# Prefix stage of a hybrid decoder block: another order of weight chunks, side work, state products and v

## What was changed

GpSimd sends the first weight chunk alone once the first quarter of the prefix input has landed, and the others after the third; before, all went after the second. The v tiles of the core's own tokens (ticks 46 to 53) now come ahead of all keys. ScalarE and VectorE do a tick's side work ahead of the tick's evacuation or convolution. VectorE's part of a state chunk moves to the tick after its transposes, its product to three ticks after them (from two) and the copy of a finished group to the fourth (from the third), with four buffers in place of three; the fourth is the memory of `rsq[0]`, free by then. Groups 1 to 3 start at ticks 26, 36 and 46 (from 25, 35 and 44), and the gains and multiplies of the last two quarters move some three ticks back.

```diff
--- before.py
+++ after.py
@@ -266,8 +266,9 @@
         dtv_p = A.lo_alloc([128, 5, NT, 32], F32)
         rsq = [A.lo_alloc([128, 256], F32) for _ in range(2)]
         rsc = A.lo_alloc([128, 3, NT], F32)
-        xw_p = [A.lo_alloc([128, 512], BF16) for _ in range(3)]
-        Btok_p = [A.lo_alloc([128, 128], BF16) for _ in range(3)]
+        NS1 = 4
+        xw_p = [A.lo_alloc([128, 512], BF16) for _ in range(NS1 - 1)] + [rsq[0].bitcast(BF16)]
+        Btok_p = [A.lo_alloc([128, 128], BF16) for _ in range(NS1)]
         assert A.lo <= A.hi, (A.lo, A.hi)
         A.lo = LO_A
 
@@ -428,20 +429,20 @@
         conv_m_units = [(blk, tg) for blk in conv_m_blocks for tg in range(NG)]
 
         PT_DENSE = ([("x", n) for n in range(8)] + [("dt",)] + [("x", n) for n in range(8, 20 * NG)] + [("h", b) for b in range(20, 24)] + [("vp",)]
-                    + [("k", "p", u) for u in range(2)] + [("k", "k", u) for u in range(2 * NG)] + [("v", ti) for ti in range(NT)] + [("q", "q", u) for u in range(8 * NG)])
+                    + [("v", ti) for ti in range(NT)] + [("k", "p", u) for u in range(2)] + [("k", "k", u) for u in range(2 * NG)] + [("q", "q", u) for u in range(8 * NG)])
         TICKS = len(PT_DENSE)
         x_tick = {n: t for t in range(TICKS) for n in [PT_DENSE[t][1] if PT_DENSE[t][0] == "x" else None] if n is not None}
         DT_TICK = 8
         S1_TICK = {}
-        for g, t0 in enumerate((16, 25, 35, 44)):
+        for g, t0 in enumerate((16, 26, 36, 46)):
             for c in range(NT):
                 S1_TICK[t0 + c] = (g, c)
         MN_ROWS = {10 + 2 * ti: ti for ti in range(NT)}
         MN_ROOT = 25
         MN_DIAG = 26
         MN_WIDE = 28
-        MN_GAIN = {13: (0, 0), 17: (0, 1), 21: (1, 0), 23: (1, 1), 35: (2, 0), 36: (2, 1), 39: (3, 0), 40: (3, 1)}
-        MN_MUL = {30: (0, 0), 31: (0, 1), 33: (1, 0), 34: (1, 1), 37: (2, 0), 38: (2, 1), 41: (3, 0), 42: (3, 1)}
+        MN_GAIN = {13: (0, 0), 17: (0, 1), 21: (1, 0), 23: (1, 1), 38: (2, 0), 39: (2, 1), 42: (3, 0), 43: (3, 1)}
+        MN_MUL = {29: (0, 0), 31: (0, 1), 33: (1, 0), 35: (1, 1), 40: (2, 0), 41: (2, 1), 44: (3, 0), 46: (3, 1)}
 
         CONV0 = {"p": 0, "m": 20}
         zunits = [(fb, tg) for fb in range(16) for tg in range(NG)]
@@ -601,7 +602,7 @@
                     g, c = s // NT, s % NT
                     bk = claim(stb, ("s1", g), "dve") if c == 0 else stb.bank(("s1", g))
                     e.wait_ge(s_aux_dve, aux.freed(("s1", s)))
-                    e.matmul(out=bk[:, 0:512], lhsT=Btok_p[s % 3], rhs=xw_p[s % 3], start=(c == 0), stop=(c == NT - 1)).then_inc(s_s1, 1)
+                    e.matmul(out=bk[:, 0:512], lhsT=Btok_p[s % NS1], rhs=xw_p[s % NS1], start=(c == 0), stop=(c == NT - 1)).then_inc(s_s1, 1)
 
                 def ssd_tokens(tag, c, XX, XB):
 
@@ -713,8 +714,8 @@
                                 i = tg * TPG + ti
                                 ins = e.matmul(out=bk[:, ti * 128:(ti + 1) * 128], lhsT=C("ones"), rhs=rsd[:, i, :], start=True, stop=True)
                             ins.then_inc(s_aux, 1)
-                    if t - 2 in S1_TICK:
-                        s1_state(S1_TICK[t - 2][0] * NT + S1_TICK[t - 2][1])
+                    if t - 3 in S1_TICK:
+                        s1_state(S1_TICK[t - 3][0] * NT + S1_TICK[t - 3][1])
                     if t in S1_TICK:
                         s1_tokens(S1_TICK[t][0] * NT + S1_TICK[t][1])
                 rot(open_rot[0], open_rot[1], MW)
@@ -982,6 +983,23 @@
                 open_conv = None
                 for t in range(TICKS):
                     d = PT_DENSE[t]
+                    if t in MN_ROWS:
+                        ti = MN_ROWS[t]
+                        e.wait_ge(s_xt[ti % 4], 16 * (ti // 4 + 1))
+                        e.activation(out=xt[ti % 4], in_=xt[ti % 4], func=AF.Square, accum_out=rsc[:, 0, ti:ti + 1]).then_inc(s_msq, 1)
+                    if t == MN_ROOT:
+                        e.wait_ge(s_msq, NT)
+                        e.activation(out=rsc[:, 1, :], in_=rsc[:, 0, :], func=AF.Sqrt, scale=1.0 / D, bias=C("epsn")).then_inc(s_msq, 1)
+                    if t == MN_WIDE + 1:
+                        for tg in range(NG):
+                            e.wait_ge(s_aux, aux.filled(("mrs", tg)))
+                            e.activation(out=rsm[:, tg * MW:(tg + 1) * MW], in_=aux.bank(("mrs", tg))[:, 0:MW], func=AF.Copy).then_inc(s_aux_act, 1)
+                    if t in MN_GAIN:
+                        q, half = MN_GAIN[t]
+                        e.wait_ge(s_xl[q], 32)
+                        for k in range(8 * half, 8 * half + 8):
+                            ins = e.activation(out=xq[q % 2][:, k, :], in_=xq[q % 2][:, k, :], func=AF.Copy, scale=C("gmix", k, k + 1))
+                        ins.then_inc(s_mxg, 1)
                     if d[0] == "x":
                         evac("p", d[1], conv_p)
                     elif d[0] == "h":
@@ -1011,23 +1029,6 @@
                     if t == DT_TICK + 6:
                         e.wait_ge(s_dt1, 3)
                         e.activation(out=dtv_p[:, 4, :, :], in_=dtv_p[:, 4, :, :], func=AF.Exp).then_inc(s_dt2, 1)
-                    if t in MN_ROWS:
-                        ti = MN_ROWS[t]
-                        e.wait_ge(s_xt[ti % 4], 16 * (ti // 4 + 1))
-                        e.activation(out=xt[ti % 4], in_=xt[ti % 4], func=AF.Square, accum_out=rsc[:, 0, ti:ti + 1]).then_inc(s_msq, 1)
-                    if t == MN_ROOT:
-                        e.wait_ge(s_msq, NT)
-                        e.activation(out=rsc[:, 1, :], in_=rsc[:, 0, :], func=AF.Sqrt, scale=1.0 / D, bias=C("epsn")).then_inc(s_msq, 1)
-                    if t == MN_WIDE + 1:
-                        for tg in range(NG):
-                            e.wait_ge(s_aux, aux.filled(("mrs", tg)))
-                            e.activation(out=rsm[:, tg * MW:(tg + 1) * MW], in_=aux.bank(("mrs", tg))[:, 0:MW], func=AF.Copy).then_inc(s_aux_act, 1)
-                    if t in MN_GAIN:
-                        q, half = MN_GAIN[t]
-                        e.wait_ge(s_xl[q], 32)
-                        for k in range(8 * half, 8 * half + 8):
-                            ins = e.activation(out=xq[q % 2][:, k, :], in_=xq[q % 2][:, k, :], func=AF.Copy, scale=C("gmix", k, k + 1))
-                        ins.then_inc(s_mxg, 1)
                 e.wait_ge(s_mu, NQ)
                 for g in range(4):
                     e.wait_ge(s_st_dve, g + 1)
@@ -1304,6 +1305,30 @@
                 open_rope = None
                 for t in range(TICKS):
                     d = PT_DENSE[t]
+                    if t - 1 in S1_TICK:
+                        g, c = S1_TICK[t - 1]
+                        n = g * NT + c
+                        key = ("s1", n)
+                        bk = aux.bank(key)[:].bitcast(BF16)
+                        e.wait_ge(s_dt1, 4)
+                        e.wait_ge(s_aux, aux.filled(key))
+                        if n >= NS1:
+                            e.wait_ge(s_s1, n - NS1 + 1)
+                        e.tensor_tensor(out=xw_p[n % NS1].rearrange("p (h d) -> p h d", h=8), in0=bk[:, 0:512].rearrange("p (h d) -> p h d", h=8),
+                                        in1=bc(dtv_p[:, 4, c, g * 8:(g + 1) * 8].unsqueeze(2), [128, 8, 64]), op=ALU.mult)
+                        e.tensor_copy(out=Btok_p[n % NS1], in_=bk[:, 512:640]).then_inc(s_aux_dve, 1)
+                    if S1_TICK.get(t - 4, (0, 0))[1] == NT - 1:
+                        g = S1_TICK[t - 4][0]
+                        e.wait_ge(s_s1, NT * (g + 1))
+                        e.tensor_scalar(out=S32[:, g, :], in0=stb.bank(("s1", g))[:, 0:512], scalar1=C("flag"), scalar2=None, op0=ALU.mult).then_inc(s_st_dve, 1)
+                    if t in MN_MUL:
+                        q, half = MN_MUL[t]
+                        e.wait_ge(s_aux_act, aux.freed(("mrs", q * 256 // MW)))
+                        e.wait_ge(s_mxg, 2 * q + half + 1)
+                        ins = e.tensor_tensor(out=UT[:, 8 * half:8 * half + 8, q * 256:(q + 1) * 256], in0=xq[q % 2][:, 8 * half:8 * half + 8, :],
+                                              in1=bc(rsm[:, q * 256:(q + 1) * 256].unsqueeze(1), [128, 8, 256]), op=ALU.mult)
+                        if half == 1:
+                            ins.then_inc(s_mu, 1)
                     if d[0] == "x":
                         conv("p", d[1], conv_p)
                     if open_rope is not None:
@@ -1333,30 +1358,6 @@
                         e.wait_ge(s_msq, NT + 1)
                         chain(e.reciprocal(out=rsc[:, 2, :], in_=rsc[:, 1, :]))
                         e.tensor_tensor(out=rsd, in0=bc(C("ident").unsqueeze(1), [128, NT, 128]), in1=bc(rsc[:, 2, :].unsqueeze(2), [128, NT, 128]), op=ALU.mult).then_inc(s_mrd, 1)
-                    if t in MN_MUL:
-                        q, half = MN_MUL[t]
-                        e.wait_ge(s_aux_act, aux.freed(("mrs", q * 256 // MW)))
```

(25 more changed lines are left out.)

## The program it belongs to

```python
def rmsnorm(x, g, eps=NORM_EPS):
    xf = x.astype(jnp.float32)
    y = xf * lax.rsqrt(jnp.mean(xf * xf, axis=-1, keepdims=True) + eps)
    return (y * g.astype(jnp.float32)).astype(x.dtype)
...
        u = rmsnorm(h, g_mix[i])
        proj = u @ w_in[i]
        q, k, v, z, xbc, dt_raw, g_a, g_s = jnp.split(proj, offsets, axis=-1)

        q = apply_rope(q.astype(f32).reshape(b, s, ATTN_HEADS, HEAD_DIM), positions)
        k = apply_rope(k.astype(f32).reshape(b, s, KV_HEADS, HEAD_DIM), positions)
        v = v.astype(f32).reshape(b, s, KV_HEADS, HEAD_DIM)
        attn = sliding_window_sink_attention(q, k, v, sinks[i]).astype(x.dtype)
        out_a = attn @ w_attn_br[i]

        xbc = jax.nn.silu(causal_depthwise_conv(xbc, conv_w[i], conv_b[i])).astype(f32)
        xs, bm, cm = jnp.split(xbc, [D_INNER, D_INNER + SSM_GROUPS * D_STATE], axis=-1)
        xh = xs.reshape(b, s, SSM_HEADS, SSM_HEAD_DIM)
        dt = jax.nn.softplus(dt_raw.astype(f32) + dt_bias[i].astype(f32))
...
    states = jnp.einsum('bclgn,bcgel,bclgep->bcgepn', bc, decay_states, xd)
```

## Baseline

| | us |
|---|---|
| median of 3 runs | 2749.46 |
| lowest, highest | 2692.28, 2763.35 |
| time of the profiled execution | 2689.13 |
| its span | 2687.6 (slowest of 8 cores, 2675.5 to 2687.6) |
| TensorE busy | 2390.9 (89%) |
| VectorE busy | 1203.6 (45%) |
| ScalarE busy | 651.7 (24%) |

### Its profile

The page is one execution under the profiler, slowest core; times in us unless marked ns, Lnnn a source line. Parts: engine busy times, 40 slices in busy tenths (PEclk is TensorE's granted clock), DMA queues, the critical chain, the costliest instruction groups (busy, mean ns, idle before and its releaser), DMA issues.

```text
span 2687.6 us, 33443 instructions; the slowest of 8 cores (2675.5 to 2687.6 us)
## 1 busy us (share of the span) xinstructions
PE 2390.9 (89%) x11842; PEld 1104.2 (41%) x11842; DVE 1203.6 (45%) x1679; ACT 651.7 (24%) x1218; POOL 551.7 (21%) x602
## 2 busy tenths in 40 slices
PE   5887689975557989999999999999999999999793
PEld 4433444432223434444444444444444444444341
DVE  4667345668884136642222334132232322326577
ACT  3454122334343446641101110000000000002222
POOL 0001000028883000000001421201112021125233
PEclk9989798987778989999999999999999999999896
DMA  8746533420001322224445635443344443343143
GB/s 234 158 94 122 102 63 64 79 48 1 1 1 32 63 47 48 40 48 79 79 77 130 148 61 94 79 77 73 71 79 79 79 76 69 75 79 65 39 77 134
DMA packets 35297, 205.81 MB, mean 77 GB/s; under 512 B 4288, under 2 KB 6720, under 8 KB 14528
## 3 DMA queue, kind: packets, MB, share of 16 engines
q0 software_dynamic: 23904, 158.61, 32.6%
q1 hardware_dynamic: 11232, 45.07, 5.3%
HBM read 352.69 MB, written 8.39 MB: 134 GB/s over the span
## 4 chain that ended last, share of the span: by engine, by line
PE 71%; DVE 14%; issue 5%; DMA 3%; ACT 3%; POOL 1%; SPq 1%; DVEq 1%; POOLq 0%; ACTq 0%
PE pb L503 52%; PE pb L832 11%; DVE arena L1252 5%; DVE arena L1386 2%; DMA arena<-w_ple_proj 1%; POOL arena L1548 1%; PE pb L735 1%; DVE arena L1250 1%; DVE arena L1513 1%; PE pb L675 1%; DMA arena<-arena 1%; PE pb L756 1%; DVE arena L1468 1%; ACT arena L941 1%; DVE arena L1270 1%
## 5 line engine op out<-in xcount | busy, mean ns | idle before, releaser
L503 PE MATMUL pb<-arena 128*128 128x512 bf16 x7872 | 1746.9, 382 | 45.6 <-DVE arena L1295 18.4
L503 PEld LDWEIGHTS pb<-arena 128*128 128x128 bf16 x7872 | 770.8, 99 | 997.7 <-issue 107.7
L832 PE MATMUL pb<-arena 128*128 128x512 bf16 x1408 | 304.9, 379 | 6.7 <-DVE arena L1494 6.7
L1148 ACT ACTIVATE arena<-pb 128x512 f32<-128x512 f32 x88 | 52.2, 598 | 785.4 <-DVE pb L1474 785.4
L832 PEld LDWEIGHTS pb<-arena 128*128 128x128 bf16 x1408 | 137.4, 98 | 174.2 <-issue 9.5
L1458 DVE TENSOR_TENSOR arena<-pb,arena 128x512 f32<-128x512 f32 x192 | 132.8, 692 | 153.7 <-PE pb L832 153.3
L1474 DVE TENSOR_TENSOR pb<-pb,arena 128x512 f32<-128x512 f32 x120 | 83.5, 697 | 239.4 <-PE pb L503 238.8
L1252 DVE SCALAR_TENSOR_TENSOR arena<-arena 128x1024 f32<-128x1024 f32 x132 | 169.5, 1284 | 14.1 <-DVE arena L1252 0.5
L1494 DVE TENSOR_TENSOR arena<-pb,arena 128x512 bf16<-128x512 f32 x88 | 60.8, 691 | 245.4 <-PE pb L503 241.6
L1629 POOL TENSOR_TENSOR arena<-arena 128x512 f32<-128x512 f32 x88 | 111.1, 1263 | 236.5 <-ACT arena L1148 236.5
L1527 POOL DMA_DIRECT2D arena<-w_in x56 | 29.8, 533 | 570.9 <-PE pb L503 440.1
(11 more groups left out here) (194 smaller groups left out, 1941.7 us busy)
## 6 DMA issues: line engine op xcount, KB each, us to landing
arena<-w_in POOLq DMA_DIRECT2D x56, 1024.0 KB, 8.7
arena<-w_gate POOLq DMA_DIRECT2D x22, 1024.0 KB, 8.7
arena<-w_up POOLq DMA_DIRECT2D x22, 1024.0 KB, 8.7
arena<-w_down POOLq DMA_DIRECT2D x20, 1024.0 KB, 8.7
arena<-xpq SPq DMA_DIRECT2D x4, 2048.0 KB, 22.7
arena<-xq SPq DMA_DIRECT2D x4, 2048.0 KB, 16.1
arena<-x SPq DMA_DIRECT2D x8, 1024.0 KB, 13.4
arena<-w_ssd_br POOLq DMA_DIRECT2D x8, 1024.0 KB, 8.7
```

Of the source, the lines that this page charges most:

```text
L503: ins = e.matmul(out=bk[:, 0:MW], lhsT=wb[:, k, cb * 128:(cb + 1) * 128], rhs=(src[k][:, tg * MW:(tg + 1) * MW] if src is MG else src[:, k ...
L832: ins = e.matmul(out=bk[:, 0:MW], lhsT=wdn[:, k, cb * 128:(cb + 1) * 128], rhs=ACTT[:, ring + k, tg * MW:(tg + 1) * MW], start=(k == 0), s ...
```

## On the chip

Change in run time: -1.1%.

The kernel after takes 2663.32 us (median of 4 runs, 2661.72 at the lowest). The ratio to before is 0.9894, 95% interval [0.9865, 0.9923]: 28 us less, a clear gain, and within 2%. Runs in which the cores of one die were given a lower clock are left out of every ratio here.

What follows compares the result with a forecast made beforehand. In the first 392 us TensorE was taken as the longest engine, though it stands still in the second half of the stage. Gains of 10 + 9 + 1 = 20 us off 2689 gave 2669, predicted as 2670 us, range 2650 to 2735.

Steps and rivals of the forecast that it cites:

- v in the hole: Prefix stage, 16.9 us wait for the first key's rotation: eight v tiles ahead of the keys fill it, 10 us gained.
- its 44 us: Spread of cosines and sines: takes some 44 us from the third quarter's multiply, at 260.3 us, until 304.09 us.
- The deduction: Third quarter's multiply and spread start three ticks later, v waits for the fourth quarter: 10 us of 14 remain.
- State waits and slower clock: Prefix stage: more distance and side work first cut 29.0 us of waits by 9 us; fewer lowered-clock products save 1 us.
- The start: First projection: gains nothing, since it follows the normalised input, done at 45.1 us, not the weights.
- The feared side: Prefix stage: later multiplies delay v and spread together, the hole grows, state waits only change name: 2700 us, no separate chance.

## Looking back

### Why the prediction was right, and where its sum was short

The kernel became 1.06% faster (ratio 0.9894 [0.9865, 0.9923], 2663.3 us); the prediction was 2670 us, 20 us off the profiled level of 2689, and less than 2%. Direction, place and cause were right; one term was too small by almost half.

**The main cause.** The measured gain is 27.2 us between the third xBC product and the main dt projection, from 316.0 to 288.8 us, and 18.7 to 18.9 us of it is the place of the v tiles ahead of the keys: alone, that edit took the stage from 316.0 to 297.3 us, and with it alone undone the stage went from 288.8 to 307.7 us. It works by closing the hole in which TensorE stood still until the cosines and sines had been spread over the partitions: 15.6 us before (mean of 8 cores, 16.9 on the core shown), nothing after.

The hole was the difference of two times, and moving either closes it. The tables were late because of weight chunks: the kernel before with three chunks held back until the tables had landed had them 24.3 us after the start of the spread in place of 41.8, lost the hole without moving one product, and had a stage of 297.3 us too. The keys were early; v in front puts them off. How the two share in the change is an estimate: with v alone moved, the first rotation was due 219.2 us after the third xBC product, and the tables of before came 222.9 us after it, so the tables would have been 3.7 us late, less than the 10 us or so that TensorE can run on. In the whole change the rotation was due at 210.4 us; there the quicker spread is needed for the last few us. It has two sources: with the keys first again it took 32.4 us in place of 41.8, and with v in front at most 28.8, since a single weight chunk serves the eight tiles and GpSimd sends none from 267.0 to 289.5 us.

**v in the hole, counted as 10 us: right way, too small.** The prediction said that eight v tiles, 14 us of TensorE, would fill the hole, less 4 us because the spread and v start later, and it left the spread at its 44 us. The deduction is the step that failed. The spread did not start later (181.2 us after the third xBC product before, 181.6 after), it took at most 28.8 us and not 44, and v waited 2.2 us for the last multiply. So the hole closed altogether, and the place of v gave 18.7 to 18.9 us. With v alone moved, 16.4 us of that were idle time of TensorE in the stage (52.0 to 35.5 us); the other 2.3 us its busy time (264.0 to 261.7 us), with the granted clock at 0.94 in place of 0.92 (means of 8 cores). When the v chunk was loaded four times over, which brings seven chunks beside the spread while v's work stays in front, the tables landed 55.0 us after the start of the spread (mean of 8 cores) and the stage was 311.7 us: that much delay the work can't cover. A hint of this stood in the trace before: the last spread DMA took 22.60 us to land for 36 KB; after the change the same 36 KB took 2.9 us.

**State waits and slower clock, counted as 9 + 1 us: right.** The clock is small, as forecast: over the whole change TensorE's busy time in the stage fell by 1.3 us. With v put back behind the keys, the rest of the change still gave 8.3 us (316.0 to 307.7). The wait of 10.3 us for the finished state went entirely and that for the token copies fell from 18.7 to 10.9 us, as forecast ("perhaps half"). The prediction also said that part would return under other names, and it did: 6.5 us for the norm's diagonal, 2.2 us for the last multiply and 2.1 us in the sums of dt. Putting the side work back behind each step's main work cost 5.6 us, so about two thirds of this term is the order within a step; the rest was not taken apart.

**The start, counted as nothing: right.** One weight chunk sent first changes nothing, since the first two groups of products wait 18.4 us for the normalised input in both traces. The third xBC product began at 80.2 us before and at 81.3 us after (means of 8 cores, which lie 4 to 5 us apart in each).

**The feared side, 2700 us, did not come.** The later multiplies did cost something: v waits 2.2 us for the last of them. With the keys first they made the hole wider than before, 20.1 us against 16.9. It was v in front that kept this from counting. That the late multiplies would delay the spread did not come about either: it began as early as before.

### What to carry to other kernels

When a small DMA takes far longer to land in one place than in another, look at what the other queues carry in that stretch before you fill the wait with work: holding back loads that nobody needs yet gave 18.7 us here with one added wait, as much as reordering the products. Each cure alone closed the same hole, so the two can hardly add up; they were not run together in the kernel before. The order of products also sets when ring buffers come free, and so when the prefetch hits the DMA engines; products that share one chunk make a quiet stretch, and small transfers that something waits for belong into it. Give side work that another engine waits for its place ahead of the step's long operation (5.6 us here).

### What the hardware showed that I had not expected

Two queues shared the DMA engines by packets, not by bytes. In the kernel before, from 285 to 290 us, each queue moved 116 packets, but 0.83 MB of weights against 0.09 MB of spread, a packet of the spread being some nine times smaller. The counts are as even from 270 to 285 us (102 and 99, 98 and 99, 103 and 103). Where the chunks ran out, in the change with the keys first, from 290 to 295 us, the spread moved 1071 packets against 49. A 36 KB transfer so took 22.4 us beside the 1 MB chunks, and 2.9 us in the quiet stretch after the change. The Trainium skill, page "DMA: Bandwidth & Descriptors", section "Queues, rings and completion order", says that each DMA engine goes round its queues one packet at a time; the equal counts here agree with it.

What each chunk cost the spread shows in four runs in which VectorE waited for the tables (times from the spread's start to the first rotation, means of 8 cores; chunks sent from within 0.2 us of that start until the tables landed, on the core shown):

| kernel | chunks sent | us |
|---|---|---|
| before, chunks held back | 2 | 24.3 |
| the change with the keys first | 3 | 32.4 |
| before | 5 | 41.8 |
| the change with the v chunk loaded four times | 7 | 55.0 |

That is some 5 to 8 us for each 1 MB chunk.

Starting the 32 spread DMAs took SyncE itself from 260.42 to 281.33 us before, about 0.67 us each. With the chunks held back the tables were there 2.5 us after the last start, so there the starts are nearly all of the spread's time.
